# Projection of a hybrid encoder layer: keys and latents of two token blocks at once, own queries third, rotary keys and gates computed by token beside the values

## The edit

The weights are cut anew: `w_k` has the 512 key and the 128 latent columns, `w_v` has 256 value columns, the 8 gates, the 32 rotary columns and the other 256 value columns. In front, each chunk of `w_k` is used for blocks 1 and 2 together, then come the values of both blocks, then the own queries, whose weights land in two slots and are split into three; then blocks 3 to 8, each in the order latents, values, keys. The gates and rotary keys are columns of the value product (two matmuls of 296 and 256 columns in two banks, where there was one of 512); the rotation is done with tokens on the partitions, and a transpose on PE per 128 tokens (`turn`) puts rotary keys and gates where they were. The diff, cut to its core:

```diff
-COL_K, COL_V, COL_LAT, COL_MISC = 0, W_HEADS, 2 * W_HEADS, 2 * W_HEADS + KV_LORA
-W_KV = COL_MISC + MISC
+MISC = HEADS + ROPE
+GATE0 = 3 * ROPE
+TURNED = GATE0 + HEADS
+PACK = TURNED + ROPE
+W_K, W_V = W_HEADS + KV_LORA, W_HEADS + MISC
 W_Q = W_HEADS + Q_LORA
...
+        Q_SLOTS, Q_RAW = 3, 2
+        late = slice(SEQ - 2 * W_Q, SEQ)
+        in_hi, in_lo, in_kr = (keep[k][:, late].rearrange("p (s c) -> p s c", s=2) for k in ("lat_hi", "lat_lo", "krs"))
+        wq = [[in_hi[:, 0, :], in_hi[:, 1, :], in_kr[:, 0, :]], [in_lo[:, 0, :], in_lo[:, 1, :], in_kr[:, 1, :]]]
+        wq_raw = keep["q_raw"][:, :, :].rearrange("p a b -> p (a b)")[:, 0:Q_RAW * W_Q].rearrange("p (s c) -> p s c", s=Q_RAW)
...
-        k_ps, lm_ps, v_ps, sum_ps = banks[0:2], banks[2], banks[3:5], banks[5]
-        q_ps, lat_sum_ps, rope_ps = banks[5:8], banks[6], (banks[5], banks[7])
+        lat_ps, sum_ps = banks[2], banks[7]
+        turn_ps = lat_ps[0:TURNED, 1, :]
+        v_ps = [keep["psum"][:, 3 + 2 * t:5 + 2 * t, :] for t in range(2)]
+        q_ps = [banks[0], banks[1], banks[3]]
+        rope_ps, plain_ps = (banks[3], banks[5]), (banks[4], banks[6])
+
+        def k_ps(n, b):
+            return banks[5 + b] if n == 1 else banks[b]
...
+        NORMS = [("x", 1), ("x", 2), ("lat", 1), ("lat", 2), ("x", 0), ("x", 3), ("q", 0), ("lat", 3)]
+        for n in range(4, BLOCKS):
             NORMS += [("x", n), ("lat", n)]
         ORDER = {norm: i for i, norm in enumerate(NORMS)}
-        COUNT_X = 2 * KC
+
+        FIRST_LOADS = [x for c in range(KC) for x in (("x", *QUARTERS[c]), ("w", c))]
...
                 sp.dma_start(gains[:, :], io["gain_mix"]).then_inc(gains_landed, 16)
+                for kind, *which in FIRST_LOADS:
+                    (load_x if kind == "x" else load_w)(*which)
...
-                for i in range(2 * KC):
-                    if i % 2 == 0:
-                        load_x(i // KC, i % KC // 2)
+                          (lat_gains[:, :], io["gain_lat"]), (bias[rows, :], io["gate_bias"])]
+                for i in range(KC, 2 * KC):
                     load_w(i)
-
...
                 load_trig(1)
                 load_trig(2)
                 for q in range(QTR):
-                    load_x(2, q)
...
+                    load_x(0, q)
+                load_wq(0)
+                load_wq(1)
+                for b in range(2):
+                    store_keys(1, b)
+                load_wq(2)
+                store_values(1, 0)
+                load_wq(3)
+                store_values(1, 1)
+                for q in range(QTR):
+                    load_x(3, q)
+                for b in range(2):
+                    store_keys(2, b)
+                load_wq(4)
+                for t in range(2):
+                    store_values(2, t)
+                store_gates(1)
+                for i in range(5, KC):
+                    load_wq(i)
+                for n in range(3, BLOCKS):
+                    load_trig(n)
...
+                for kind, *which in FIRST_LOADS:
+                    (high if kind == "x" else high_weight)(*which)
+                for i in range(KC, 2 * KC):
                     high_weight(i)
-                for q in range(QTR):
-                    high(2, q)
-                deviation(("x", 0))
                 deviation(("x", 1))
-                latent_square(1)
-                high_keys(1)
+                deviation(("x", 2))
+                for n in (1, 2):
+                    latent_square(n)
+                high_query_weight(0)
+                high_query_weight(1)
+                for b in range(2):
+                    high_keys(1, b)
+                high_query_weight(2)
                 for t in range(2):
                     values(1, t)
-                for n in range(2, BLOCKS):
+                for q in range(QTR):
+                    high(0, q)
+                deviation(("lat", 1))
+                for b in range(2):
+                    high_keys(2, b)
+                values(2, 0)
+                gates(1)
+                deviation(("lat", 2))
+                deviation(("x", 0))
+                values(2, 1)
+                for q in range(QTR):
+                    high_query_weight(Q_SLOTS + q)
+                    high(3, q)
+                for c in range(Q_SLOTS + QTR, KC):
+                    high_query_weight(c)
+                for n in range(3, BLOCKS):
+                    if n > 3:
...
 
                 def read_latent(n):
 
-                    r = rstd[:, n % 2, :]
-                    dve.wait_ge(lm_done, n)
+                    dve.wait_ge(lat_done, n)
                     if n > 2:
                         dve.wait_ge(lat_squared, n - 2)
-                    nc.vector.tensor_tensor(lat_raw[:, n % 2, :], lm_ps[:, 0, :], r, ALU.mult).then_inc(lat_in, 1)
-                    if n > 2:
-                        dve.wait_ge(gate_log, n - 2)
-                    nc.vector.tensor_tensor(gate[rows, n % 2, :], lm_ps[rows, 1, :], r[rows], ALU.mult).then_inc(gate_in, 1)
+                    src = lat_ps[:, int(n == 2), :]
+                    nc.vector.tensor_tensor(lat_raw[:, n % 2, :], src, rstd[:, PLACE[n] % 2, :], ALU.mult).then_inc(lat_in, 1)
+
+                def rotary_key(n):
+
+                    dve.wait_ge(v_read, 2 * n)
                     dve.wait_ge(trig_landed[n % 2], 16 * ((n + 1) // 2))
-                    low_rows, high_rows = slice(0, ROPE), slice(ROPE, 2 * ROPE)
-                    nc.vector.tensor_tensor(kr_a[0:ROPE, :], lm_ps[low_rows, 1, :], trig[low_rows, n % 2, :], ALU.mult)
-                    op = nc.vector.tensor_tensor(kr_b[0:ROPE, :], lm_ps[high_rows, 1, :], trig[high_rows, n % 2, :], ALU.mult)
-                    op.then_inc(lm_read, 1)
-                    dve.wait_ge(lm_read, n)
-
-                def rotary_key(n):
-                    krs, tok = keep["krs"], cols(n - 1, BT)
-                    link(nc.vector.tensor_tensor(kr_a[0:ROPE, :], kr_a[0:ROPE, :], kr_b[0:ROPE, :], ALU.add))
-                    link(nc.vector.tensor_tensor(kr_a[0:ROPE, :], kr_a[0:ROPE, :], rstd[0:ROPE, n % 2, :], ALU.mult))
-                    link(nc.vector.tensor_copy(krs[0:ROPE, tok], kr_a[0:ROPE, :]))
-                    nc.vector.tensor_copy(krs[2 * ROPE:3 * ROPE, tok], krs[0:ROPE, tok].bitcast(F32))
...
+                for kind, *which in FIRST_LOADS:
+                    (low if kind == "x" else low_weight)(*which)
+                for i in range(KC, 2 * KC):
                     low_weight(i)
-                for q in range(QTR):
-                    low(2, q)
-                variance(("x", 0))
                 variance(("x", 1))
-                inverse(("x", 1), rstd[:, 1, :])
+                variance(("x", 2))
+                norm_tokens(1)
                 by_token(1)
                 read_latent(1)
-                read_keys(1)
+                for b in range(2):
+                    read_keys(1, b)
+                norm_tokens(2)
+                by_token(2)
+                read_latent(2)
+                for c in range(Q_SLOTS):
+                    low_query_weight(c)
+                for b in range(2):
+                    read_keys(2, b)
+                for q in range(QTR):
+                    low(0, q)
                 rotary_key(1)
-                inverse(("x", 0), rstd[:, 0, :])
+                norm_of_latent(1)
+                norm_of_latent(2)
+                gate_sums(1)
+                variance(("x", 0))
+                norm_tokens(0)
+                rotary_key(2)
+                for q in range(QTR):
+                    low_query_weight(Q_SLOTS + q)
+                    low(3, q)
+                for c in range(Q_SLOTS + QTR, KC):
+                    low_query_weight(c)
                 read_queries()
-                for n in range(2, BLOCKS):
-                    if n + 1 == BLOCKS:
-                        gate_sums(n - 1)
+
+                dve.wait_ge(q_chunk_done, KC)
+                nc.vector.memset(keep["krs"][GATE0:P, :].bitcast(F32), 1.0)
+                variance(("x", 3))
+                norm_tokens(3)
+                by_token(3)
+                for n in range(3, BLOCKS):
+                    if n > 3:
+                        read_keys(n - 1, 1)
+                    read_latent(n)
                     if n + 1 < BLOCKS:
                         for q in range(QTR):
                             low(n + 1, q)
-                    variance(("x", n))
...
                 def v_part(n, t, c):
-                    return product(v_ps[t][:, :, :].rearrange("p a c -> p (a c)"), acts(n, c, cols(t, P)),
-                                   weights(c, COL_V, W_HEADS), c == 0, c == KC - 1)
+
+                    for k, (i, j) in enumerate(((0, 0), (0, 1), (1, 0))):
+                        for bank, part in enumerate((slice(0, HALF // 2 + MISC), slice(HALF // 2 + MISC, W_V))):
+                            op = nc.tensor.matmul(v_ps[t][:, bank, 0:part.stop - part.start], acts(n, c, cols(t, P))[i],
```

(145 more changed lines are left out.)

491 lines of the change are left out of this document (235 added, 256 removed).

## What the kernel has to compute

```python
h = _rmsnorm(x, g_mix)
p = einsum('bsd,dc->bsc', h, w_in)      # 512 q, 512 k, 512 v, 8 gates, 256 q latent, 128 kv latent, 32 rotary key
fq, fk, fv, f_logit, q_lat, kv_lat, k_rope_raw = split(p, IN_SPLITS)
log_f = log_sigmoid(f_logit + b_f)
logcum = cumsum(log_f, axis=1)          # over all tokens
...
cq  = einsum('bsr,rc->bsc', _rmsnorm(q_lat, g_q), w_q_up)
ckv = einsum('bsr,rc->bsc', _rmsnorm(kv_lat, g_kv), w_kv_up)
k_rope = _rope(k_rope_raw, pos)         # x1*cos - x2*sin, x2*cos + x1*sin
```

## Where the time went without the edit

| what | before |
|---|---|
| time, median of 3 | 714.35 us |
| the profiled execution's own time, and its span | 711.63 us, 709.8 us |
| PE busy over the span | 669.2 us (94%) |
| DVE, ACT, POOL busy over the span | 500.4, 323.6, 96.2 us |
| stretch 0 to 54 us: PE busy, granted clock | 43.18 us, 1.00 |
| stretch 54 to 83 us: PE busy, granted clock | 23.90 us, 0.88 |
| stretch 112 to 141 us, one block: PE, DVE, ACT busy | 29.00, 26.64, 15.11 us |
| PE's waits from 30 us to the end of the projection | 2.7, 1.8, 1.0 and 0.5 us |
| first matmul of the program | 9.79 us |

### One profiled run, no edit

One profiled execution on the slowest core, in us unless ns is written; L12 is line 12 of the kernel. 1 busy time (PEld: TensorE's weight loads), 2 busy tenths in 40 slices (PEclk: granted clock), 3 DMA queues, 4 the chain that ended last, 5 costly groups with the idle time before them and its releaser, 6 DMA issues. The chain is left out here.

```text
span 709.8 us, 10960 instructions; the slowest of 8 cores (704.8 to 709.8 us)
## 1 busy us (share of the span) xinstructions
PE 669.2 (94%) x4254; PEld 582.0 (82%) x4254; DVE 500.4 (70%) x843; ACT 323.6 (46%) x502; POOL 96.2 (14%) x72
## 2 busy tenths in 40 slices
PE   4998899999999998599999999999999999999995
PEld 4986889989899897488888876766888999888994
DVE  4668989999897788566667658767756655555554
ACT  5565233743743544446333433523455544455443
POOL 2224112322322135030000000100000000000001
PEclk9999999999999999689999999999999999999998
DMA  7883423325423303935454130001837666666521
GB/s 184 240 234 111 102 64 90 94 76 139 94 72 96 136 16 107 186 71 120 110 132 91 31 122 28 0 1 35 279 131 225 219 181 191 193 185 196 186 89 60
DMA packets 69291, 87.25 MB, mean 123 GB/s; under 512 B 37268, under 2 KB 55524, under 8 KB 68068
## 3 DMA queue, kind: packets, MB, share of 16 engines
q1 hardware_dynamic: 69240, 86.55, 43.9%
HBM read 72.77 MB, written 13.79 MB: 122 GB/s over the span
## 5 line engine op out<-in xcount | busy, mean ns | idle before, releaser
L669 PE MATMUL psum<-k_work_hi,p_w_hi 128*128 128x256 f32 (+1 forms) x408 | 117.7, 288 | 1.0 <-DVE p_w_lo L466 1.0
L669 PE MATMUL psum<-k_work_hi,p_w_lo 128*128 128x256 f32 (+1 forms) x408 | 114.5, 281 | 0.0
L669 PE MATMUL psum<-k_work_lo,p_w_hi 128*128 128x256 f32 (+1 forms) x408 | 114.5, 281 | 0.0
L1647 DVE TENSOR_TENSOR c_w_lo<-k_w_raw,c_w_hi 128x1024 fp32r<-128x1024 f32 x48 | 58.6, 1222 | 32.3 <-ACT c_w_hi L1567 32.1
L669 PEld LDWEIGHTS psum<-k_work_hi,p_w_hi 128*128 128x128 f32 (+1 forms) x408 | 74.0, 181 | 3.4 <-DVE p_w_lo L466 2.7
L669 PEld LDWEIGHTS psum<-k_work_lo,p_w_hi 128*128 128x128 f32 (+1 forms) x408 | 74.1, 182 | 0.6
L669 PEld LDWEIGHTS psum<-k_work_hi,p_w_lo 128*128 128x128 f32 (+1 forms) x408 | 74.1, 182 | 0.0
L1075 DVE CUSTOM_DVE_ANT_0 f_scratch<-psum,f_max_masks 128x512 f32<-128x512 f32 x64 | 43.5, 692 | 20.1 <-PE psum L1153 9.7
L669 PE MATMUL psum<-p_w_hi,k_work_hi 128*128 128x512 f32 x128 | 51.5, 403 | 0.5 <-DVE p_var L484 0.5
L1567 ACT ACTIVATE c_w_hi<-k_w_raw 128x1024 fp32r<-128x1024 f32 x48 | 49.2, 1048 | 4.9 <-PEq L1293 3.1
L669 PE MATMUL psum<-p_w_hi,k_work_lo 128*128 128x512 f32 x128 | 51.1, 399 | 0.0
(11 more groups left out here) (260 smaller groups left out, 1862.1 us busy)
## 6 DMA issues: line engine op xcount, KB each, us to landing
k_w_raw<-w_ff SPq DMA_DIRECT2D x64, 512.0 KB, 4.4
k_work_raw<-x_t SPq DMA_DIRECT2D x32, 256.0 KB, 4.6
feat<-p_w_raw SPq DMA_DIRECT2D x32, 256.0 KB, 3.1
p_w_raw<-w_kv SPq DMA_DIRECT2D x8, 612.0 KB, 6.1
f_ka<-feat SPq DMA_DIRECT2D x8, 512.0 KB
f_kb<-feat SPq DMA_DIRECT2D x8, 512.0 KB, 6.7
f_v<-v_dram SPq DMA_DIRECT2D x8, 512.0 KB, 5.3
k_w_raw<-w_o SPq DMA_DIRECT2D x8, 512.0 KB, 8.5
```

Source lines behind the costliest of these rows:

```text
L669: op = nc.tensor.matmul(out, w[i], a[j], start=start and k == 0, stop=stop and k == 2, skip_group_check=shared)
L1647: nc.vector.tensor_tensor(w_lo[i % RING], raw[:, i % RAW, :], w_hi[i % RING].bitcast(F32), ALU.subtract).then_inc(w_ready, 1)
```

## Expected

The prediction took PE to set the projection's time, busy 29.0 us a block. It summed +12 us in front, -9.5 in blocks 3 to 8 and +1.5 at the end to about +4 us: 718.3 us, range 708 to 727.

## Measured

Slower: a run takes 4.4% more time than it did.

The changed kernel takes 745.64 us (744.49 to 746.64, 4 runs) against 713.97 us (712.94 to 715.41, 4 runs): ratio 1.0442 [1.0417, 1.0466], slower by 31.7 us. Measured again later, beside more executions of the kernel before, it is 745.12 against 713.04 us, 1.0448 [1.0413, 1.0483]. The forecast was 718.3 us, 708 to 727; the direction came, the size did not.

A forecast was written before the change was run, and what follows sets the result against it.

The forecast's parts named there:

- The first hole: In front, block 2's values wait some 24 us for the bank ACT reads; PE idles about 11 us.
- The front in sum: Up to block 3: 1.5 later start, 21 in holes, 3 less work, 8 given back; about 12 us later.
- The hole in the queries: In the own queries, the fourth chunk's split stands behind gates and three norms: PE idles about 7 us.
- the reloads of query weights: In the own queries, each two-slot reload takes a landing and two splits: 3 us more.
- the old form's waits and slow stretch: In front, the old waits and the clock at 0.88 give back some 8 us.
- Blocks 3 to 8: In the projection, less PE column work saves 1.6 us a block, nearly 10 us; -9.5 in the sum.
- PE loses 1.6 us a block, and DVE should stay below PE.: In projection blocks, PE work falls 1.6 us; DVE, 26.64 us before, loses rotary work and stays below PE.
- The end: At the projection's end, keys come last with a high, a low and a store behind: adds 1 to 2 us.
- The range: Whole kernel: 708 to 727 us around the forecast of 718.3 us.

The follow-up runs named there:

- The same new kernel: Changed kernel with front reordered, early square root, and holes of 4.6 and 5.9 us closed by DVE order: 727.05 us (1.0002) and, on another chip, 725.35 us (1.01).

## Looking back

### Why the prediction was right in its direction and wrong by 27 us

The change was forecast at 718.3 us and measured at 745.64 (before 713.97). **The main cause of the loss: after the change PE no longer works through the projection without a gap at full clock.** PE stands idle some 20 us in front for reads and splits that ACT and DVE do late, and then a block of 256 tokens takes 31.0 us at a granted clock of 0.81, where it took 29.0 at 1.00; the six blocks from 3 on take 187.2 us in place of 174.2. With the orders of PE's norm sums, ACT, DVE and the loads and stores mended in front, and nothing else, the kernel went from 745.1 to 729.7 us on one chip (713.0 before the change). With the square root for the next block's norm taken ahead of the gate functions as well, and in a form whose longest PE wait in the projection is 3.36 us, cores that kept the clock took 706.0 and 707.6 us on two chips, against 708.3 and 708.2 for the kernel before on the same chips. What is left of the saving there is 0.6 to 2.3 us, hardly more than cores differ among themselves (with a wait of 8 us at the end of the projection still in it), and the delivered order and the clock each bury it.

1. *The first hole, forecast at 11 us: right.* It was 10.99 us, by the chain that was named: PE waits for the bank of values, whose read by ACT stands behind the third query weights (ACT idle for 8.46 us until they land), and these behind the key stores and two norms.
2. *The front in sum, forecast at +12 us: nearly right, +14.0.* The hole in the queries was 5.0 us where 7 were expected, at the place and for the reason named. The 3 us expected for the reloads of query weights did not come; 2.5 us came elsewhere, where PE's sums over the own tokens waited for a read by DVE, and small waits of 1.2 and 0.5 us on top. So the total, 20.1 us against 21 forecast, is in part luck. The rest was not tested by itself; the likeliest part of it is that PE worked from 75 us on at a granted clock of 0.81 or 0.50, where the forecast had it at full clock and counted 8 us as given back from the old form's waits and slow stretch.
3. *Blocks 3 to 8, forecast at -9.5 us: this step failed, it was +13.0.* The term took two things for granted, that the granted clock stays and that PE stays the engine that sets the pace.
   - The forecast took the clock of the old blocks, 1.00, for the new ones. Measured were 0.81 and 31.03 us a block. In the measured kernel this is the part that counted: PE was busy for 31.00 of 31.00 us of such a block, and against its own 27.26 us at full clock that is 3.8 us a block. The 2.9 us wait in block 3 comes on top.
   - "PE loses 1.6 us a block, and DVE should stay below PE." The first half is right: with the loop mended a block took 27.26 us at full clock, 27.4 forecast. The second judged DVE by its busy time (26.6 us before) and not by the loop that it is part of. ACT took the square root for the next norm only after the first half of the keys, the gates and three table loads; DVE waited 6.7 us for it in each block and read the next results late. So, where the clock stays, a block of the changed order settles at 29.5 to 29.8 us, more than before: some 2.5 us a block over PE's own time, or 15 us over six, the whole forecast gain and more. In the page this is the 40.5 us that DVE stands ahead of its reciprocals (11.5 before); the early square root alone took them from 37.6 to 11.7 in the mended kernel. The two limits overlap, so they don't add: mending the loop alone moved nothing (731.2 against 729.7 us), since a core at 0.81 needs 31.03 us either way, and the slowest core was such a one.
4. *The end, forecast at +1.5 us: mis-sized, +6.8.* The forecast counted a read, a split and a store behind the last keys. It left out that ACT puts the last block's gates, with two table loads of 1.28 us, between the two halves of the keys; DVE waits 5.3 us for them and takes the gate sums before it reads the last keys at 305.05 us. And it left out POOL, which makes the low part of these keys and behind it the rotary sums of the queries: POOL is busy from 306.48 to 314.19 us, and the attention stage starts on all engines at 314.5. The last store has landed by then. PE stood 8.0 us there, 1.7 before. This is read from the trace; no run changed the order at the end, and the wait was still 8.0 us on cores that kept the clock in the mended kernels with the early square root.
5. *The range, 708 to 727.* It covered errors in the lengths of holes, and none in what paces a block. Point 3 alone is off by 22.5 us.

The split of the value matmul in two, the first suspect for both the PE time and the clock, is cleared of the PE time: alone in the kernel before it costs 0.15 us a block (29.19 against 29.04). For the clock nothing speaks for it: 9 of 16 pairs of cores fell with it against 12 of 28 without, on a chip where both fall.

For the clock, what is shown: on the chip where the kernel before never fell (0 of 28 pairs of cores in all its executions), the changed kernel fell in 15 of 16, and with the longest holes in front cut from 11 to some 6 us in 19 of 40, counting the kernels with and without the early square root. A hole of some 12 us put into the old kernel was followed at once by a fall on two cores of a profile, and these took 740.3 and 735.0 us while the other six with the same hole took 718.8 to 722.3; but on that chip the kernel before fell as well, in 23 of 68 pairs against 11 of 24 with the hole, so that the hole makes falls more frequent is not shown by it. And with no wait over 3.36 us the new order fell in 37 of 44 pairs on a chip where the kernel before fell in 3 of 52, from about 20 us on in the profile. So the new front brings the fall; holes seem to add to it and are not needed; what in the front does it without them is open.

### What to carry to other kernels

When a change takes work off the bounding engine, walk once around the loop that feeds it (which read frees the bank, which instruction of another engine stands ahead of that read, what table loads lie between), since an engine at 70% busy can still set the pace by the order of its queue. A read that frees PSUM for PE goes ahead of every operation that waits for a DMA or for a later stage. And a saving in PE time is worth its length only while the granted clock stays; hold it against a block time at the lower clock before it is promised.

### What the runs showed of the hardware

**A third level of the clock.** Besides 1.00 and 0.50 (2.4 and 1.2 GHz), cores were granted 0.81, for about 160 us at a time (74.5 to 234, 124 to 284, 83.5 to 243 us, and 523.5 to 683 in the feed-forward part). In the projection such a stretch began 0.5 to 7.5 us after the clock's return to 1.00, or at 17.5 to 22.5 us with the first matmul at 10; the one at 523.5 us began with the clock at 1.00 for 190 us. It took pairs of cores (0 and 1, 2 and 3, 4 and 5, 6 and 7) and ended under full load, as in the window 236 to 240 us above with PE busy for 4.00 of 4.00 us. The old block took 32.81 instead of 29.04 us in it, the new one 31.03 instead of 27.26.

The Trainium skill, page "TensorE: Matmul & The Clock Gate", section "Part 1: The HAM clock gate (the "warmup" mystery)", tells of a peak-current limiter that takes a die to 13/16 of the clock once three of its cores run dense matmuls, and holds it while the load lasts. The level agrees with these traces: 0.8125 against the 0.81 of the rows. The rest agrees in part at most: in one profile whole dies fell (cores 4 to 7 at 75 us, 0 to 3 at 107), but in another cores 6 and 7 alone, from 124 us; it ended in the middle of the load, and the kernel before ran eight cores densely at 1.00 for 200 us.

**Chips differ.** The kernel before fell in 0 of 28, 3 of 52, 12 of 28 and 23 of 68 pairs on four chips. The same new kernel is 1.0002 [0.9945, 1.0059] of it on one and 1.01 [1.0047, 1.0153] on another.

**Table loads.** One took 1.28 us and three in a row started 1.73 and 1.72 us apart, with an 8-row activation between them (232.24, 233.97, 235.69 us), the square root following 0.02 us after the third. The Trainium skill, page "ScalarE: Activation LUTs", section "What ACT_TABLE_LOAD costs", gives about 1283 ns for the load, which agrees, and 2.66 us with the drain; that whole price does not show here, where load and activation together took 1.7 us.
